# Start addresses of the rounded weights in SBUF: one phase for every piece, or a phase of its own for each

## The diff under test

`w_hi` and `w_lo` become functions of the piece number m. Each slot is 64 floats (256 bytes) longer, and piece m starts inside its slot at its own multiple of 16 bytes, by one formula for the high and another for the low part. With m = 0, 1, 2, ... the high part's offset in units of 16 bytes is 0, 3, 5, 8, 10, 13, 15, 2, 4, ..., the low part's 4, 11, 15, 6, 10, 1, 5, 12, 0, ... All readers and writers go through the functions. To make room, `tril` and `blk` are dropped with the GpSimd instructions that fill them. All other tensors behind `w_lo` move by 768 to 1536 bytes, by multiples of 256, so their phase stays what it was. No instruction on TensorE, VectorE, ScalarE or SyncE is added, removed or put in another place.

```diff
-        w_hi = sb("w_hi", [P, PARTS, PIECE], F32R)
-        w_lo = sb("w_lo", [P, PARTS, PIECE], F32R)
+        w_his = sb("w_hi", [P, PARTS, PIECE + 64], F32R)
+        w_los = sb("w_lo", [P, PARTS, PIECE + 64], F32R)
+
+        def w_hi(m):
+            o = 4 * ((5 * (m // 2) + 3 * (m % 2)) % 16)
+            return w_his[:, m % PARTS, o:o + PIECE]
+
+        def w_lo(m):
+            o = 4 * ((11 * (m // 2) + 7 * (m % 2) + 4) % 16)
+            return w_los[:, m % PARTS, o:o + PIECE]
+
...
-        tril = sb("tril", [P, P])
-        blk = sb("blk", [P, P])
...
         def colview(t, n):
-            return t[:, n, :].rearrange("p (k n) -> p k n", k=KT)
+            return t(n).rearrange("p (k n) -> p k n", k=KT)
...
             def take_high(chunk):
 
                 m = part[chunk]
                 reached[0] = m + 1
                 pe.wait_ge(S("hi_split"), m + 1)
-                return m % PARTS
+                return m
...
-                    v.tensor_tensor(w_lo[:, m % PARTS], ring_at(index[split[m]]), w_hi[:, m % PARTS].bitcast(F32), ALU.subtract)\
+                    v.tensor_tensor(w_lo(m), ring_at(index[split[m]]), w_hi(m).bitcast(F32), ALU.subtract)\
                         .then_inc(S("pieces_split"), 1)
...
-                    a(w_hi[:, m % PARTS], ring_at(index[split[m]]), ACT.Copy).then_inc(S("hi_split"), 1)
+                    a(w_hi(m), ring_at(index[split[m]]), ACT.Copy).then_inc(S("hi_split"), 1)
...
-            for ap in (tri[:], tril[:], blk[:], lvl0[:], cmk[:], hmask[:], lvl[:], trif[:]):
+            for ap in (tri[:], lvl0[:], cmk[:], hmask[:], lvl[:], trif[:]):
                 ins = gp.memset(ap, 1.0)
...
-            for ap in (tri[:], tril[:], blk[:]):
-                keep(grid(ap, CH), [[-CH, P // CH], [0, CH]], 0, 1)
-                keep(grid(ap, CH), [[CH, P // CH], [0, CH]], CH - 1, -1)
+            keep(grid(tri[:], CH), [[-CH, P // CH], [0, CH]], 0, 1)
+            keep(grid(tri[:], CH), [[CH, P // CH], [0, CH]], CH - 1, -1)
             keep(tri[:], [[1, P]], 0, -1)
-            keep(tril[:], [[-1, P]], -1, 1)
```

More of the change, by code:

```diff
@@ L359, in colview @@
         def colview(t, n):
-            return t[:, n, :].rearrange("p (k n) -> p k n", k=KT)
+            return t(n).rearrange("p (k n) -> p k n", k=KT)
         def rowview(t, n):
-            return t[:, n, :].rearrange("p (k n) -> p k n", k=2)
+            return t(n).rearrange("p (k n) -> p k n", k=2)
         def arrived(eng, name):
@@ L496, in very_first @@
             def very_first(chunk, lo, ready):
-                n, reached[0] = part[chunk] % PARTS, part[chunk] + 1
+                n, reached[0] = part[chunk], part[chunk] + 1
                 wh, wl = colview(w_hi, n), colview(w_lo, n)
@@ L605, in low @@
                     return part(t, b, x_lo, w)
-                wh, wl = (w[:, n, :].rearrange("p (k n) -> p k n", k=KT // 2) for w in (w_hi, w_lo))
+                wh, wl = (w(n).rearrange("p (k n) -> p k n", k=KT // 2) for w in (w_hi, w_lo))
                 rounded(0, 0)
@@ L613, in pair_with_norm @@
                 n = take_high(names[1])
-                wh_, wl_ = (w[:, n, :].rearrange("p (k n) -> p k n", k=KT // 2) for w in (w_hi, w_lo))
+                wh_, wl_ = (w(n).rearrange("p (k n) -> p k n", k=KT // 2) for w in (w_hi, w_lo))
                 rounded(0, 1)
@@ L873, in gate_up @@
                 if e == 0:
-                    n = part[("gu", half)] % PARTS
+                    n = part[("gu", half)]
                     pe.wait_ge(S("first_high"), half + 1)
@@ L877, in gate_up @@
                     n = take_high(("gu", 2 * e + half))
-                wh, wl = (w[:, n, :].rearrange("p (u k n) -> p k u n", u=2, k=KT // 2) for w in (w_hi, w_lo))
+                wh, wl = (w(n).rearrange("p (u k n) -> p k u n", u=2, k=KT // 2) for w in (w_hi, w_lo))
                 tiles = tiles_of(e)
@@ L1692, in _ @@
             ve.wait_ge(S("first_weights"), 16)
-            v.tensor_copy(w_hi[:, 0, halves[0]], ring[:, 0, halves[0]]).then_inc(S("first_hi"), 1)
+            v.tensor_copy(w_hi(0)[:, halves[0]], ring[:, 0, halves[0]]).then_inc(S("first_hi"), 1)
             for h in range(2):
@@ L1699, in _ @@
                 ve.wait_ge(S("hi_split" if h else "first_hi"), 1)
-                v.tensor_tensor(w_lo[:, 0, halves[h]], ring[:, 0, halves[h]], w_hi[:, 0, halves[h]].bitcast(F32), ALU.subtract)\
+                v.tensor_tensor(w_lo(0)[:, halves[h]], ring[:, 0, halves[h]], w_hi(0)[:, halves[h]].bitcast(F32), ALU.subtract)\
                     .then_inc(S("pieces_split" if h else "first_lo"), 1)
@@ L2198, in low_half @@
                 lo, w, r = (x.rearrange("p (u k n) -> p u k n", u=2, n=W)[:, :, 2 * h:2 * h + 2]
-                            for x in (w_lo[:, m % PARTS], w_hi[:, m % PARTS], ring_at(index[("gu", 0)])))
+                            for x in (w_lo(m), w_hi(m), ring_at(index[("gu", 0)])))
                 ve.wait_ge(S("hi_split" if h else "first_high"), m + 1 if h else 1)
@@ L2364, in _ @@
             arrived(act, split[0])
-            a(w_hi[:, 0, half], ring[:, 0, half], ACT.Copy).then_inc(S("hi_split"), 1)
+            a(w_hi(0)[:, half], ring[:, 0, half], ACT.Copy).then_inc(S("hi_split"), 1)
             pieces[0] = 1
@@ L2703, in rounded_half @@
                 w, r = (x.rearrange("p (u k n) -> p u k n", u=2, n=W)[:, :, 2 * h:2 * h + 2]
-                        for x in (w_hi[:, part[chunk] % PARTS], ring_at(index[chunk])))
+                        for x in (w_hi(part[chunk]), ring_at(index[chunk])))
                 a(w, r, ACT.Copy).then_inc(S("hi_split" if h else "first_high"), 1)
```

## The program it belongs to

```python
def sqrelu_mlp(x, w1, w2):
    return jnp.square(jax.nn.relu(x @ w1)) @ w2

x = layer_norm(ALPHA * x + mix, ln1_g[i], ln1_b[i])
x = layer_norm(ALPHA * x + sqrelu_mlp(x, mlp_w1[i], mlp_w2[i]), ln2_g[i], ln2_b[i])
```

## Baseline

| | |
|---|---|
| median of 3 runs | 1168.17 us (1167.16 to 1170.75) |
| the profiled execution's own time | 1169.73 us |
| its span in the trace | 1168.0 us |
| TensorE matmuls busy | 1144.8 us, 98% of the span, 6669 instructions |
| weight loads busy (beside the matmuls) | 994.5 us, 85% |
| VectorE busy | 819.4 us, 70% |
| ScalarE busy | 625.5 us, 54% |
| GpSimd busy | 156.5 us, 13% |
| granted TensorE clock | 0.999 of 2.4 GHz |
| read from HBM | 202.63 MB, mean 174 GB/s |

### Profiler output for the unedited kernel

One profiled execution on the slowest core, in us unless ns is written; L12 is line 12 of the kernel. 1 busy time (PEld: TensorE's weight loads), 2 busy tenths in 40 slices (PEclk: granted clock), 3 DMA queues, 4 the chain that ended last, 5 costly groups with the idle time before them and its releaser, 6 DMA issues.

```text
span 1168.0 us, 16605 instructions
## 1 busy us (share of the span) xinstructions
PE 1144.8 (98%) x6669; PEld 994.5 (85%) x6669; DVE 819.4 (70%) x1043; ACT 625.5 (54%) x783; POOL 156.5 (13%) x137
## 2 busy tenths in 40 slices
PE   8999999999999999999999999999999999999997
PEld 8977888888899888888889999889988868888775
DVE  6467976666964788666697953597267677568887
ACT  4464643344565553443457754685476336457763
POOL 8700220000420013000033040003210000000000
PEclk9999999999999999999999999999999999999999
DMA  9724466556365347656535431443246408669990
GB/s 272 173 87 145 145 224 208 181 184 211 111 217 175 120 151 241 189 188 200 183 115 172 144 109 41 154 167 109 72 150 214 160 1 288 216 213 329 365 354 36
DMA packets 138478, 204.74 MB, mean 175 GB/s; under 512 B 14132, under 2 KB 97811, under 8 KB 138403
## 3 DMA queue, kind: packets, MB, share of 16 engines
q1 hardware_dynamic: 136178, 195.79, 51.5%
q0 software_dynamic: 2224, 7.90, 2.1%
HBM read 202.63 MB, written 1.05 MB: 174 GB/s over the span
## 4 chain that ended last, share of the span: by engine, by line
PE 80%; DVE 8%; DMA 4%; SPq 3%; ACT 3%; issue 1%; DVEq 0%; ACTq 0%
PE PS L449 20%; PE PS L454 14%; PE PS L677 11%; PE PS L489 9%; PE PS L647 8%; DVE w_lo L1562 3%; PE PS L1343 2%; DMA ring<-in_expert_w_up 2%; ACT w_hi L2300 2%; PE PS L593 2%; PE PS L1356 2%; SPq L2995 2%; DVE st L1591 1%; SPq L2935 1%; PE PS L1268 1%
## 5 line engine op out<-in xcount | busy, mean ns | idle before, releaser
L1562 DVE TENSOR_TENSOR w_lo<-ring,w_hi 128x2048 fp32r<-128x2048 f32 x169 | 400.1, 2375 | 131.6 <-ACT w_hi L2300 130.3
L2300 ACT ACTIVATE w_hi<-ring 128x2048 fp32r<-128x2048 f32 x168 | 321.1, 1914 | 171.2 <-PE PS L454 111.8
L449 PE MATMUL PS<-w_hi,o_hi 128*128 128x512 f32 x340 | 133.4, 392 | 2.1 <-DVE o_lo L1830 1.1
L449 PE MATMUL PS<-w_hi,o_lo 128*128 128x512 f32 x340 | 132.8, 391 | 0.0
L2312 ACT ACTIVATE AR<-PS 128x512 f32<-128x512 f32 x100 | 55.7, 597 | 94.9 <-PE PS L1343 38.1
L489 PE MATMUL PS<-x_both,w_hi 128*128 128x512 f32 x448 | 106.1, 389 | 0.0
L489 PEld LDWEIGHTS PS<-x_both,w_hi 128*128 128x128 f32 x448 | 84.1, 188 | 17.5
L454 PE MATMUL PS<-x_both,w_lo 128*128 128x256 f32 x656 | 85.4, 283 | 0.2 <-DVE w_lo L1700 0.2
L454 PE MATMUL PS<-w_lo,o_hi 128*128 128x512 f32 x340 | 85.6, 389 | 0.0
L454 PEld LDWEIGHTS PS<-x_both,w_lo 128*128 128x128 f32 x656 | 83.4, 191 | 2.5 <-DVE w_lo L1700 0.4
L677 PE MATMUL PS<-w_hi,x_both 128*128 128x512 f32 x320 | 84.6, 400 | 0.2 <-DVE x_both L2089 0.2
(11 more groups left out here) (506 smaller groups left out, 1999.0 us busy)
## 6 DMA issues: line engine op xcount, KB each, us to landing
ring<-in_mlp_w SPq DMA_DIRECT2D x64, 1024.0 KB, 5.4
ring<-in_w_in SPq DMA_DIRECT2D x32, 1024.0 KB, 6.6
ring<-in_c_w_in SPq DMA_DIRECT2D x12, 1024.0 KB, 5.3
ring<-in_expert_w_gate SPq DMA_DIRECT2D x24, 512.0 KB, 4.8
ring<-in_expert_w_up SPq DMA_DIRECT2D x24, 512.0 KB, 6.2
ring<-in_expert_w_down SPq DMA_DIRECT2D x11, 1024.0 KB, 6.9
ring_e<-in_expert_w_down SPq DMA_DIRECT2D x5, 1024.0 KB, 6.8
ring<-in_a_w_in SPq DMA_DIRECT2D x4, 1024.0 KB, 8.2
```

Source lines behind the costliest of these rows:

```text
L449: mm(out, a, b, start=first and i == 0, stop=False, skip_group_check=True)
L1562: v.tensor_tensor(w_lo[:, m % PARTS], ring_at(index[split[m]]), w_hi[:, m % PARTS].bitcast(F32), ALU.subtract)\
L2300: a(w_hi[:, m % PARTS], ring_at(index[split[m]]), ACT.Copy).then_inc(S("hi_split"), 1)
```

## A guess before measuring

The prediction took TensorE's matmul pitches to bound the kernel (98% busy). Its terms 8.2 - 2.8 - 0.6 = +4.8 us gave 1174.5 on the profiled execution; with the runs' median 1.56 us lower, it forecast 1173.0 us, range 1156 to 1180.

## On the chip

The edit cost 0.77% of the run time.

The changed kernel takes 1177.72 us (median of 4 runs, 1176.96 to 1179.61), the kernel before on the same chip 1168.51. The ratio is 1.0077, interval 1.0064 to 1.009: slower by 9 us. The forecast was 1173.0 within 1156 to 1180. The profiled spans are 1176.6 us after and 1168.0 us before, +8.6 us, at a granted clock of 0.998 and 0.999.

A forecast was written before the change was run, and what follows sets the result against it.

The forecast's parts named there:

- The mechanism: On TensorE, streamed operand and weight load settle into a rhythm at one phase; new distances between them change the pitch.
- the count of the 512-column matmuls: Some 2,900 fp32r matmuls, 600 already unsettled; three quarters of the other 2,300, so 1,700, get a nonzero distance.
- The price: Each settled 512-column matmul at a nonzero distance costs +4.8 ns; 1,700 of them give +8.2 us.
- The bound of 9 ns: Upper limit on the added time of one 512-column matmul, from the dearest single pitches in the trace before.
- 256 columns: Three quarters of the settled 256-column matmuls, 1,450, gain 1.9 ns each: -2.8 us.
- lower bounds: Largest gain per matmul: -6.7 ns, for 512 columns half the surcharge (16 cycles), for 256 columns 113.3 against 120 ns.
- rival A: Streams no longer meet, pitches fall to 220 and 113.3 ns: -21 us, 1147; smaller case 1158 to 1164; chance 0.35.
- Layout, masks and split: Split on VectorE and ScalarE at most 34 ns a piece dearer, masks some 2 us less on GpSimd; costed at nothing.
- The GpSimd gap: GpSimd's 2.94 us wait for ScalarE until 42.17 grows as dropped masks save some 2 us; no effect on time.
- the end: In the last 100 us part of the chain is DMA, where slower TensorE costs less: 0.6 us taken off.
- B: Rhythm returns at every distance, only steps cost: +2.8 us, 1171; or phase doesn't matter: 1168; chance together 0.25.
- C: Out of rhythm and dearer: 9 ns on 1,700 matmuls, nothing back from 256 columns: +15 us, 1183; chance 0.07.

The follow-up runs named there:

- together32: Changed kernel with every piece 32 bytes into its slot and all tensors behind `w_lo`, activations included, moved by 32 bytes too: 1169.99 us, ratio 1.0011.
- activations32: Changed kernel with every piece at offset 0 and everything behind `w_lo`, activations included, moved by 32 bytes: 1177.87 us, ratio 1.0075.
- own256: Changed kernel with pieces starting by turns at 0 or 256 bytes in their slots, in both parts: 1168.67 us, ratio 1.0003.
- all128: Changed kernel with every piece, high and low, at a constant offset of 128 bytes: 1179.39 us, ratio 1.0098.
- all4: Changed kernel with every piece, high and low, at a constant offset of 4 bytes: 1188.34 us, ratio 1.0163.
- pad_only: Changed kernel with longer slots and dropped masks kept, but every piece at offset 0: 1170.02 us, ratio 1.0004.
- all16: Changed kernel with every piece, high and low, at a constant offset of 16 bytes: 1174.43 us, ratio 1.0048.
- mix208: Changed kernel with offset 208 bytes only for parts held against 256 columns, 0 for all others: 1164.94 us, ratio 0.9977.
- lo_only: Changed kernel with its formula kept for the low parts and offset 0 for the high parts: 1174.86 us, ratio 1.0048.
- all240: Changed kernel with every piece, high and low, at a constant offset of 240 bytes: 1183.28 us, ratio 1.0129.
- hi_only: Changed kernel with its formula kept for the high parts and offset 0 for the low parts: 1177.81 us, ratio 1.0085.

## Review

### Why the prediction was right, and by how much it was off

**The mechanism held, as far as the runs reach.** The prediction said that the pitch depends on how the streamed operand and the held one stand to each other, that 512 columns lose and 256 gain. All three are seen: 226.7 against 228 to 237 ns, 120 against 117 to 119, and together32 beside activations32 shows that it is the distance. The rows named as what would show it came out: 3.71 for the forecast's 3.70, 1.88 for 1.88, the split at 2291 ns. That the two streams meet and fall into step with each other is the prediction's picture of it, and no run shows it.

The size didn't hold: the forecast's sum is +4.8 us and the measured difference 9. Count and price were both too low, as the next two paragraphs say. That the time still lies in the range is due to its upper end, which had been set well above the sum, at 1180.

**The failed step is the count of the 512-column matmuls.** It read "three quarters of them", since only distances modulo 64 were to count. The period is 256 bytes (own256 at 1.0003, all128 at 1.0098), so fifteen of sixteen distances are not zero. The count of those already out of rhythm, 600 of 2,900, was good: of 2,895 under 400 ns in both traces, 595 were unsettled before (not within 224 to 229 ns), and those changed by -0.5 ns. Of the other 2,300, 2,157 got a distance that isn't 0, not 1,700.

**The price was 5.7 ns, not 4.8.** Among the 2,157, the 442 at multiples of 64 rose by 5.1 ns and the other 1,715 by 5.9. 2,157 x 5.7 = 12.3 us, where the prediction has 8.2. The price had been taken from the earlier trace rows, sixes of which each starts new; a lasting distance was dearer here than being out of rhythm for a moment. The bound of 9 ns held for the change; all4, with 237.3, goes beyond it.

**256 columns.** Forecast 1,450 x -1.9 = -2.8 us. Measured 1,719 x -1.75 = -3.0 us over those that had been settled (within 118 to 121 ns) and got a distance that isn't 0. The mean of the narrow projection came near, and taking the mean, and not the best, is what kept the term small.

**The earlier trace rows was misread.** The prediction puts its 113.3 ns down to the 16 stationary columns and concludes that half of the surcharge hangs on the weight load; its lower bounds and rival A rest on that. It took these rows for operands at one phase, since their tiles lie 64 bytes apart. With a period of 256 they stand at 0, 64, 128 and 192, so the rows mix two causes, and the last section shows the same rows at 117 ns. How much of the surcharge hangs on the weight load is open.

**What was costed at nothing.** Layout, masks and split: pad_only at 1.0004 for the first two, and 2291 ns for the third at every start. The GpSimd gap grew as was said, by 3.9 us and not by some 2. Of the end I had taken off 0.6 us. In the last 100 us the pitches grew by 1.1 us and the waits shrank by 0.2, which can't be told from chance: in pad_only, whose pitches are those of before, the waits there grew by 2.5.

**The rivals.** B, the rhythm coming back at every distance, falls with all128: no steps and 232.3 ns throughout. It is true in one place, a held weight at +16 bytes (all16). A, a lower pitch, is false for 512 columns at every distance tried, and true at 256, though by half of its step: 116.7 ns at best on the mean, not 113.3. mix208 is A taken alone, and at 1164.94 it just misses A's smaller case, 1158 to 1164. C, with 9 ns, wasn't reached.

The forecast's two main terms put right would read 12.3 - 3.0 = +9.3 us. The measurement gave +9.

The rule of the Trainium skill that speaks for no effect, in SBUF — State Buffer (Who interferes with whom), that TensorE's read ports for the moving operand and for the weight load are independent and that it never waits on anyone, doesn't describe these runs: 1.6% of the kernel hangs on where the two operands lie to each other (all4). The 16-byte lines that the same page of the Trainium skill has (Specifications) don't explain it either: multiples of 16 bytes lose too, and the period is 256.

**What stays open.** Why a distance costs, and why +16 is harmless with the weight held and costly with it streamed; the inner cause of the pitch wasn't reached by any run. Whether a distance other than 208 or 224 serves 256 columns better. Whether the same holds for operands in another format than fp32r.

### What to carry to other kernels

Where an fp32r kernel is bound by TensorE, look at the start addresses of both operands of its matmuls modulo 256 bytes: for 512-column streams keep the distance at 0, for stationary tiles that meet 256 columns try one like 208. Read it from start-to-start distances in the timeline: TensorE's busy share doesn't show it, since busy time and span grow together (1144.8 and 1153.7 us, 98% before and after). A gain in pitch reaches the time only where no other engine is waited for behind it: of 5.9 us in mix208, 2.7 arrived. A change of addresses alone, which alters no instruction, moved this kernel by 1.6% (all4), so an unrelated buffer put ahead of the activations can look like a gain or a loss of the edit that came with it.

### What the runs showed that I had not expected

The pitch carries over from stage to stage. The narrow projections read `n_hi` and `n_lo`, whose distance modulo 256 to the streamed `x_both` the change leaves as it was. The first one has the same pitch as in the earlier trace rows in the changed kernel, 44.07 - 41.71 = 2.36 us for twenty:

```profile
41.71 0.28 PE L465 MATMUL PS<-x_both,n_hi 128*128 128x256 f32 x1
...
44.07 0.28 PE L467 MATMUL PS<-x_both,n_lo 128*128 128x256 f32 x1
```

But the one with 16 stationary columns took 1.02 us for nine in the earlier trace rows, 113.3 ns each, and now this:

```profile
619.75 0.28 PE L467 MATMUL PS<-x_both,n_lo 128*16 128x256 f32 x1
...
620.81 0.28 PE L467 MATMUL PS<-x_both,n_lo 128*16 128x256 f32 x1
```

1.06 us for nine, 117.8 ns each, with operands at the same distances as before. No edit changes the distances inside this projection, so the other traces settle whether it is its own operands. The projection with 16 columns runs twice in each of the 14 kernels. 21 of these 28 times its mean is 113.3 to 114.1 ns, and 7 times 117.1 to 117.2, and in all16, lo_only and mix208 one use is at one level and the other use at the other. At the second use the held tiles lie 512 bytes further on and all else is the same, in those three as in before, pad_only and own256, which are at the low level both times. So its own operands don't decide; what ran ahead of it is what is left, and the level then stays for all its 24 matmuls. Which property of the matmuls ahead does it isn't shown: a constant distance of 4 bytes (all4) ends in the low level, one of 240 (all240) in the high one. In the same way hi_only and lo_only show matmuls at distance 0 that pay for their neighbours.

And the effect isn't ordered by size: for a streamed weight and for the whole kernel 4 bytes are the dearest distance tried, and 128 are in the middle.
